# Weight splits ahead of a logarithm, dense steps moved within two fill lists, and two reorderings, in a two-layer hybrid decoder trunk

### What does this kernel compute?

```python
h = rms_norm(x, norm_mix_pre[l])
proj = h @ w_in[l]
...
y_a = hgrn2_mixer(a_q, a_f, a_i, a_g, lower_bounds[l], hgrn_norm_w[l])   # f = lb + (1 - lb) * sigmoid(fl); logf = log(f)
y_b = dsa_mixer(...)                                                     # _, idx = lax.top_k(score, topk)
y_c, v_c = rwkv7_mixer(...)
y_d = fox_mixer(d_q, d_k, d_v, d_f, fox_f_bias[l])
gates = jax.nn.sigmoid(gate_logits.astype(F32)).reshape(B_, T, N_BRANCHES, D_MODEL)
merged = (gates[:, :, 0] * (y_a @ w_branch[l, 0]) + gates[:, :, 1] * (y_b @ w_branch[l, 1])
          + gates[:, :, 2] * (y_c @ w_branch[l, 2]) + gates[:, :, 3] * (y_d @ w_branch[l, 3]))
x = x + rms_norm(merged @ w_out[l], norm_mix_post[l])
hm = rms_norm(x, norm_mlp_pre[l])
x = x + rms_norm(jnp.square(jax.nn.relu(hm @ w_up[l])) @ w_down[l], norm_mlp_post[l])
```

### What does the change do?

Six edits. (1) ScalarE makes the high parts of the chunks up to that of `ag0` (three chunks ahead, the two of `ai`) ahead of its wait for `a_prep` and the logarithm, where one of them was made behind the logarithm and the other after the second normalised tile. (2) In the last quarter of `enter` TensorE does all of unit 2 and then all of unit 3, where it alternated; the sum of squares stays at the half. (3) TensorE waits for VectorE to have taken `aq1` ahead of the HGRN levels. (4) Top-k has 92 steps where it had 90: the last round takes five steps more than its list where it took two, and rounds 5, 9 and 12 one less. (5) The second RWKV preparation has 16 steps where it had 13. (6) GpSimd adds the last four gated products of the last branch one low part earlier.

```diff
-        place(("b_topk", r), FILL["b_topk"][r // 8] + 2 * (r == TOPK // 8 - 1), ("gate1", 3))
+        place(("b_topk", r), FILL["b_topk"][r // 8] - (r in (5, 9, 12)) + 5 * (r == TOPK // 8 - 1), ("gate1", 3))
...
-        ... "c_prep": (16, 13), ...
+        ... "c_prep": (16, 16), ...
...
-                            for k in range(KT):
-                                if pair == 0:
+                            order = [(k, d) for k in range(KT) for d in (2 * pair, 2 * pair + 1)]
+                            if (n, pair) == (1, 1):
+                                order = [(k, d) for d in (2, 3) for k in range(KT)]
+                            for k, d in order:
+                                if pair == 0 and d == 0:
                                     pe.wait_ge(*h_ready.at(L, n * KT + k + 1))
...
-                                if (n, pair, k) == (1, 1, 3):
+                                if (n, k, d) == (1, KT - 1, 2):
                                     pe.wait_ge(*entry_added.at(L, 1))
                                     mm(ps[5][:, :], C("ones"), xsq[:, 0, :]).then_inc(*sumsq.up())
...
                 pe.wait_ge(*rstd_col.at(L, 1))
+                pe.wait_ge(*dve_took.at(L, TAKEN_BY["dve"][INDEX[("aq", 1)]]))
...
                 act.preload_act_table(ACT.Ln)
+                split_to(INDEX[("ag", 0)] + 1)
                 act.wait_ge(*a_prep.at(L, 1))
                 fn(S(2), S(2), ACT.Ln).then_inc(*a_ln.up())
...
                     norm_hi(m)
-                    if m == 1:
-                        split_to(INDEX[("ag", 0)] + 1)
...
-                        if kind == "br" and name != "branch0" and CHUNK_OF[d] == c - AHEAD - ((name, m // 4) == ("branch1", 0)):
+                        if kind == "br" and name != "branch0" and CHUNK_OF[d] == c - AHEAD - ((name, m // 4) == ("branch1", 0)) + ((name, m // 4) == ("branch3", 1)):
```

More of the change, by code:

```diff
@@ L176 @@
 FILL = {"a_level": (8, 8, 8, 8, 8, 8, 8, 8), "a_keys": 2, "a_chunk": 2, "a_norm": 4, "b_rope": (8, 4, 4, 3, 3, 3, 3), "b_ix": 1, "b_topk": (5, 6),
-        "b_att": ((1, 1), (1, 0)), "c_start": 4, "c_prep": (16, 13), "c_mask": 1, "c_level": (1, 1), "c_out": (1, 1, 1), "c_norm": 4,
+        "b_att": ((1, 1), (1, 0)), "c_start": 4, "c_prep": (16, 16), "c_mask": 1, "c_level": (1, 1), "c_out": (1, 1, 1), "c_norm": 4,
         "d_prep": 20, "d_att": (1, 1)}
@@ L656, in enter @@
                                 pe.wait_ge(*w_split.at(L, 2 * pair + 2))
-                            for k in range(KT):
-                                if pair == 0:
-                                    pe.wait_ge(*h_ready.at(L, n * KT + k + 1))
[L660 to L663, removed]
-                                if (n, pair, k) == (1, 1, 3):
+                            order = [(k, d) for k in range(KT) for d in (2 * pair, 2 * pair + 1)]
[3 more added lines that the diff above has]
+                                if pair == 0 and d == 0:
+                                    pe.wait_ge(*h_ready.at(L, n * KT + k + 1))
+                                ins = product3(bank(d)[:, HALF[n]], weights(d, k), [v[:, k, HALF[n]] for v in u], k == 0, k == KT - 1)
+                                if n == 1 and k == KT - 1:
+                                    ins.then_inc(*dense_done.up())
+                                if (n, k, d) == (1, KT - 1, 2):
                                     pe.wait_ge(*entry_added.at(L, 1))
```

### What does the profiler show before the change?

One profiled execution on the slowest core, in us unless ns is written; L12 is line 12 of the kernel. 1 busy time (PEld: TensorE's weight loads), 2 busy tenths in 40 slices (PEclk: granted clock), 3 DMA queues, 4 the chain that ended last, 5 costly groups with the idle time before them and its releaser, 6 DMA issues.

```text
span 2096.8 us, 35579 instructions
## 1 busy us (share of the span) xinstructions
PE 2003.7 (96%) x12528; PEld 1602.0 (76%) x12528; DVE 966.0 (46%) x1801; ACT 819.4 (39%) x1395; POOL 1001.0 (48%) x1225
## 2 busy tenths in 40 slices
PE   7999989999999999999989999999999999999996
PEld 6876856777688888888888767567776788888885
DVE  6737965323332613223386478743234434223134
ACT  6444255234434422222453343642344263222235
POOL 4434524314465555557534444251253755555574
PEclk9999999999999999999999999999999999999998
DMA  5222311112132233323312222111121222333333
GB/s 181 65 81 64 97 41 51 32 32 71 51 108 72 63 102 100 97 93 101 102 48 73 80 80 81 41 47 36 32 71 52 99 81 71 110 99 92 100 94 118
DMA packets 53741, 163.17 MB, mean 78 GB/s; under 512 B 5312, under 2 KB 17728, under 8 KB 53312
## 3 DMA queue, kind: packets, MB, share of 16 engines
q1 hardware_dynamic: 52416, 158.09, 23.8%
q10 hardware_dynamic: 1152, 2.86, 0.4%
HBM read 158.83 MB, written 2.10 MB: 77 GB/s over the span
## 4 chain that ended last, share of the span: by engine, by line
issue 53%; POOL 44%; POOLq 1%; DVE 1%; ACT 1%; PE 1%; DMA 0%; SPq 0%; DVEq 0%; ACTq 0%
POOL w_lo L1619 38%; POOL slab L1643 3%; POOL slab L1664 1%; POOL wx_lo L1619 1%; POOL rstd L1632 1%; POOLq L1649 0%; POOL slab L1646 0%; DMA wx_raw<-wproj 0%; POOLq L1624 0%; DVE u_lo L1727 0%; DVE slab L1718 0%; ACT u_hi L1157 0%; PE bank L597 0%; PE bank L596 0%; PE bank L595 0%
## 5 line engine op out<-in xcount | busy, mean ns | idle before, releaser
L1619 POOL TENSOR_TENSOR w_lo<-w_raw,w_hi 128x256 fp32r<-128x256 f32 x1104 | 858.1, 809 | 1062.0 <-ACT w_hi L1166 783.0
L595 PE MATMUL bank<-hn_hi,w_hi 128*128 128x512 f32 (+1 forms) x1312 | 538.5, 410 | 1.5 <-ACT slab L1391 1.3
L596 PE MATMUL bank<-hn_lo,w_hi 128*128 128x512 f32 (+1 forms) x1312 | 507.1, 386 | 0.0
L597 PE MATMUL bank<-hn_hi,w_lo 128*128 128x512 f32 (+1 forms) x1312 | 506.8, 386 | 0.0
L595 PE MATMUL bank<-u_hi,w_hi 128*128 128x512 f32 (+1 forms) x864 | 308.3, 357 | 9.2 <-DVE u_lo L1741 5.5
L595 PEld LDWEIGHTS bank<-hn_hi,w_hi 128*128 128x128 f32 x1312 | 247.7, 189 | 74.0 <-issue 25.4
L597 PE MATMUL bank<-u_hi,w_lo 128*128 128x512 f32 (+1 forms) x864 | 303.4, 351 | 0.0
L596 PE MATMUL bank<-u_lo,w_hi 128*128 128x512 f32 (+1 forms) x864 | 303.1, 351 | 0.0
L597 PEld LDWEIGHTS bank<-hn_hi,w_lo 128*128 128x128 f32 x1312 | 247.6, 189 | 50.8
L1550 ACT ACTIVATE w_hi<-w_raw 128x1024 fp32r<-128x1024 f32 x120 | 127.3, 1061 | 402.4 <-DMA w_raw<-wrest 402.3
L596 PEld LDWEIGHTS bank<-hn_lo,w_hi 128*128 128x128 f32 x1312 | 248.2, 189 | 42.5 <-issue 3.8
(11 more groups left out here) (336 smaller groups left out, 2834.5 us busy)
## 6 DMA issues: line engine op xcount, KB each, us to landing
w_raw<-wrest SPq DMA_DIRECT2D x140, 512.0 KB, 3.5
w_raw<-wmerge SPq DMA_DIRECT2D x80, 512.0 KB, 3.6
w_raw<-wproj SPq DMA_DIRECT2D x60, 512.0 KB, 3.6
wx_raw<-wproj SPq DMA_DIRECT2D x6, 512.0 KB, 4.7
slab<-rope ACTq DMA_DIRECT2D x2, 1024.0 KB, 4.8
wx_raw<-wrest SPq DMA_DIRECT2D x4, 512.0 KB, 4.6
out<-x SPq DMA_DIRECT2D x4, 512.0 KB, 3.0
x<-x_in SPq DMA_DIRECT2D x2, 512.0 KB, 9.9
```

Source lines behind the costliest of these rows:

```text
L595: mm(o_, stat[0], mov[0], start=first, stop=False)
L596: mm(o_, stat[0], mov[1], start=False, stop=False)
L597: return mm(o_, stat[1], mov[0], start=False, stop=last)
L1619: ins = pool.tensor_tensor(wchunk(1, s_)[:, cs], wload(s_)[:, cs], wchunk(0, s_)[:, cs].bitcast(f32), SUB)
```

### How long did it take before?

| what | us |
|---|---|
| median of three runs | 2100.34 |
| lowest and highest run | 2098.06, 2151.86 |
| the profiled execution's own time | 2098.64 |
| its span in the trace | 2096.8 |
| TensorE matmul busy | 2003.7 (96%) |
| GpSimd busy | 1001.0 (48%) |
| VectorE busy | 966.0 (46%) |
| ScalarE busy | 819.4 (39%) |

### What was predicted before the run?

TensorE was taken to bound the kernel, with only its short gaps to win: four terms gave 4.9 to 5.9 us a layer, 10 to 12 in two, taken as 8 because some gaps reopen, so 2092 us, range 2084 to 2101.

### What happened to the run time?

The kernel now needs 1.7% more time.

| | before | after |
|---|---|---|
| median of ten runs, us | 2099.2 | 2153.25 |
| lowest to highest, us | 2097.02 to 2151.86 | 2118.84 to 2174.11 |
| the profiled execution, us | 2098.64 | 2136.86 |
| its span, us | 2096.8 | 2135.0 |
| mean granted clock of TensorE | 0.988 | 0.966 |

The runs of both kernels spread by more than 50 us, so the ratio, 1.0169 with a 95% interval of 1.0109 to 1.0228, is made from the runs within 1.5% of each kernel's fastest; the kernel before, too, took 2131.72 to 2151.86 us in 13 of its 41 timed runs, at granted clocks of 0.957 to 0.969 where one is on record, and none of those was traced. The kernel became slower, by about 1.7% on this measure and by 2.6% between the medians.

A forecast was written before the change was run, and what follows sets the result against it.

The forecast's parts named there:

- that sum: Over four gaps, each once a layer: 4.9 to 5.9 us a layer, 10 to 12 in two, taken as 8.
- The RWKV wait: End of RWKV preparation: three more steps of about 0.7 us cover 2.1 us of a 3.2 us wait.
- The `ai` low parts: TensorE's wait of up to 5.0 us for GpSimd's low parts shrinks as GpSimd begins sooner: 1.5 to 2.5 us a layer.
- the prediction's rival: Logarithm delayed by two 1 us high parts and attention robbed of 1.4 us each show, gaps stay: 2107 us; no separate chance.
- Top-k: End of top-k: two more steps cover 1.4 of 2.3 us, last two softmax tiles lose the same steps; 0.5 us credited.
- the rival's second half: At the attention's last two softmax tiles: steps lost to top-k, 1.4 us each, show on TensorE; no separate chance.
- The merged additions: Split of the merged sum: waits of 5.5 us in four; earlier additions cut about 0.8 us a layer.

### Why was the prediction wrong?

**The main cause.** The prediction said that TensorE bounds the kernel and that a microsecond of its waits covered by dense steps is a microsecond won: 10 to 12 us in sum, 8 after some loss, 2092 us. The step that failed is that sum: it took TensorE's clock as given. In the traced runs TensorE's gaps fell together by 2.0 us (93.1 to 91.1), and its busy time rose by 40.2 us for the same 12528 matmuls. The kernel ran at 2153.25 us (2099.2 before) because the three dense steps put into the second RWKV preparation led to stretches of some 44 us at 1.2 GHz, half of the full clock, at the first RWKV chunk, one in each layer of the traced run. Each made the stage from the first masks to the norm 18.8 us longer (137.3 to 156.1); with what the steps gave back ahead of the masks, a layer lost 15.3 to 15.4 us, 30.7 of the 38.2 between the spans. With this edit put back alone the kernel took 2109.28 us and the stage 137.3; with this edit alone on the kernel before, the runs spread from 2090.28 to 2164.68 us.

**How three steps could do it.** Before, TensorE waited once for 3.2 us, ran 3.4 us at half clock, and then met two waits of 0.8 and 0.7 us. With 16 steps in place of 13 it waited 1.3, 0.9, 0.7 and 1.1 us within 12 us; part of this, by the order of the work, comes from GpSimd's two low parts beside VectorE's copies (0.95 us in place of 0.42). Filling the gaps at the masks with two dense steps, all else as in the change, gave 2102.64 us and no long stretch in the trace, with the copies as slow as in the change. Making such gaps in the kernel before, by taking the two dense steps at its first masks away, with its 3.2 us wait untouched, gave 2135.18 us and stretches of 47.8 and 30.7 us at half clock. So the gaps at the first masks are shown to be what brings the clock down there; the lost wait and the shifted steps by themselves are not (the same steps moved to the start of the stage: 2097.22 us). Why the same gaps bring the clock down in one layer and not in the other of one run stays open.

**The RWKV wait.** Three steps were to cover 2.1 us of the 3.2. They covered 1.9, while the waits at the first masks and level grew from 1.5 to 2.7 us. Where no fall followed, in the second layer of a run with this edit alone, the preparation and the stage took 204.2 us for 207.5: 3.3 us won, more than forecast, and the 3.4 us at half clock behind the long wait were gone too. The term was right, even low; what it left out, the fall of the clock, made the stage 37.5 us longer in the two layers of the traced run.

**The `ai` low parts.** 1.5 to 2.5 us a layer was right for the wait named: it fell from 5.0 to 2.4 us in each layer. But the two high parts, 2.01 us, now stand between ScalarE's sigmoids and the logarithm (start, duration, operation, kernel after):

```profile
1096.59 2.01 ACT L1169 ACTIVATE w_hi<-w_raw 128x1024 fp32r<-128x1024 f32 x2
1098.51 1.05 ACT L1331 ACTIVATE slab<-slab 128x1024 f32<-128x1024 f32 x1
```

and a wait at an HGRN level, under 0.3 us before, became 2.8 to 2.9 us a layer (4.3 where the preparation was put back). This was the first half of the prediction's rival, the logarithm put off by two high parts. That these waits follow from it is read from the order of the work; it was not run alone.

**Top-k.** A net gain of 0.5 us a layer was credited, for two more steps behind the last round that the last softmax tiles would lose. No step was added or lost: the list sums to 90 in both kernels, and TensorE did the same 270 matmuls ahead of the attention. What changed is that VectorE took products later. TensorE stood 1.9 us for a bank that VectorE now freed late, which the prediction didn't look for, came to the attention 2.0 us later, and waited there 0.9 us in place of 2.3. Run alone, the edit made the kernel slower, 1.0027 (1.0015 to 1.0038), with TensorE's idle time as before (93.3 and 93.1 us) and 6.6 us more busy time at a lower clock. So the rival's second half, an attention robbed of steps, did not happen. The rival priced both halves at 2107 us; with the RWKV edit taken out the kernel took 2109.28. That the two are close is luck: of the 12.3 us more in that trace 9.3 were busy time for the same matmuls, at a mean clock of 0.983 for 0.988.

**The merged additions.** 0.8 us a layer was expected; the waits for the split fell by 2.35 a layer (5.5 to 0.8 in two). In layer one, though, two waits for GpSimd's low parts, 2.7 us together, stand where one of 0.9 stood, so 1.8 of the 2.2 us won there came back. In layer two they did not.

### What carries over to other kernels?

On an engine that is busy 96% of the time, a gap has two prices: its own length, and what the clock does behind it. Look at the granted clock by stretches of a few microseconds wherever small products run with short waits between them, and give the few dense steps to the place where gaps crowd, not to the longest single gap: here two steps at the first masks were worth some 50 us of the median and three at the long wait at most 8. Before crediting an engine with more work, count what it does between two waits: moving entries of a list may move only another engine's work, as it did in top-k. Before adding fill, see also which work on other engines the running step count releases, and beside what it will then run.

### What did the runs show of the hardware?

- The 3.2 us wait of the kernel before was followed by 3.4 us at 1.2 GHz (6.8 in the change without its RWKV steps); gaps of at most 1.3 us, in a stage of small products, were followed by 44.4 us at 1.2 GHz in the change and by 47.8 with its RWKV steps alone. With the steps at the first masks taken out of the kernel before, gaps of up to 2.0 us there were followed by 47.8 and 30.7 us.
- Being busy did not bring the clock back there: from 360 to 404 us TensorE shows no gap, at half clock throughout. In the other stages, but for the kernel's end, the half-clock stretches were 3.4 to 10.2 us. The Trainium skill, TensorE: Matmul & The Clock Gate, Part 1, says that "the default state is throttled, and activity releases the throttle"; in this stage 4.00 us busy of every 4 did not release it, so the measurement decides here. The caveats of the same part call the trace's clock records unreliable and report a ratio of 1/4 held for over 50 us; here the ratio was a half, and the stage, 18.8 us longer, bears the record out.
- The fall is not certain at given gaps: with the RWKV steps alone, layer one fell and layer two did not, at waits equal within 0.1 us.
